# A two-layer hybrid decoder trunk: squares of three norms added on VectorE, and gate rows spread behind the first pair's four projections

## What was changed

- **Start.** TensorE multiplies block 6 itself instead of block 7; VectorE takes block 7.
- **Gate rows.** `between` comes after all four projections of the first delta pair. ScalarE's eight copies move into the first pair's `gdn_prepare`, behind the squares of q and k; the Sin stays ahead of the first copy of a projection. The first pair's head sums move from slot 9 to slot 4 and wait for all copies (`gates_ready` 2). VectorE no longer waits for the copies before the first convolution but where it reads them, and two small instructions of it come after `rows_done`.
- **Norm sums.** VectorE adds the eight squares in `rs[:, 1]` (`square_sum`, seven additions of 128x512), and TensorE makes one product with ones (`norm_sum`). In the output projections the additions are spread among the tiles; VectorE's blocks are due one tile earlier. In MLP 0 six of the eight squares, with their additions, come in the second half, the additions as hooks of units 21, 25 and 29.
- **Sums of the modulation.** Behind `o0` the sixteen columns become two phases of eight, one before and one after the norm's product. The sixteen columns that stood before unit 31 of MLP 0 stand before unit 16, their `mod_finish` in unit 17 instead of 30.
- **The loop** of `stream` is written out.

The diff, cut to its core:

```diff
...
-VEC_BLOCKS, START_SUMS = (0, 2, 3, 5, 6), (1, 0, 4, 2, 3, 7, 5, 6)
+VEC_BLOCKS, START_SUMS = (0, 2, 3, 5, 7), (1, 0, 4, 2, 3, 6, 5, 7)
...
-            def norm_sums(idx):
-                for k in range(KT):
-                    pe.wait_ge(sq_ready, (idx - 1) * KT + k + 1)
-                    m = mm(PS[:, 7, :], ones, sq[:, k % 2], k == 0, k == KT - 1)
-                    m.then_inc(sq_used, 1)
+            def norm_sum(idx):
+                pe.wait_ge(sq_used, idx * (KT - 1))
+                mm(PS[:, 7, :], ones, rs[:, 1]).then_inc(ss_out, 1)
...
-                at = SUM_SLOTS[rw]
+                at = SUM_SLOTS[rw] if rw or m > -2 else [4]
...
             def pairs(count, base, rw, sums, srcs, between, afterwards):
...
-                for _ in range(2 * KT):
+                for _ in range((2 if rw else 4) * KT):
...
             def gdn_sums(i):
...
+                if i == 0:
+                    pe.wait_ge(gates_ready, 2)
...
                     for j, (src, n) in enumerate(((rA, 8), (rB, 16))):
...
-                    if p >= GDN_PAIRS - 2:
-                        m.then_inc(rows_bc, 1)
-                pe.wait_ge(gates_ready, 2)
+                    m.then_inc(rows_bc, 1)
...
-            def stream(name, src, n, rows, wring, ready=None):
+            def stream(name, src, wring, idx, after):
...
+                for c in range(4):
+                    slot = c % 2
+                    pe.wait_ge(w_landed[slot], ((b + c) // 2 + 1) * 16)
+                    for mt in range(2):
+                        t = 2 * c + mt
+                        pe.wait_ge(tile_taken, t0 + t + 1)
+                        tile(t % 4, src, True, True, 0, slot, mt, None, wring).then_inc(tile_out, 1)
+                    mm(PS[0:1, 7, 0:1], ones1[:], ones1[:]).then_inc(w_used, 1)
+                for j, (acc, ready) in enumerate(after):
+                    mod_sums(acc, KT, ready, 5 - j)
+                    if j == 0:
+                        norm_sum(idx)
...
-            stream("o0", mix0, 4, 1, wrings[0])
-            mod_sums(macc2[:, EARLY_BLOCKS * 256:], 2 * (LAYER0_REST - EARLY_BLOCKS), 2, 5)
-            norm_sums(1)
+            stream("o0", mix0, wrings[0], 1, ((macc2[:, 8 * 256:], 2), (macc2[:, 4 * 256:], 2)))
             for u in range(UNITS):
...
-                if u == UNITS - 1:
-                    pe.wait_ge(mod_ready, 4)
+                if u == UP_UNITS:
+                    pe.wait_ge(mod_ready, 5)
...
-            pe.wait_ge(mod_ready, 5)
-            norm_sums(2)
+            pe.wait_ge(mod_ready, 6)
+            norm_sum(2)
...
-            stream("o1", hT, 4, 1, wrings[1])
-            mod_sums(macc1, 8, 6, 5)
-            norm_sums(3)
+            stream("o1", hT, wrings[1], 3, ((macc1, 6),))
...
-                do(ts(hgains[QK:QK + HALF], hgains[QK:QK + HALF], -1.0, None, ALU.mult))
-                do(dve.memset(tabq[0:C], 1.0))
...
-            dve.wait_ge(gates_ready, 2)
+            do(ts(hgains[QK:QK + HALF], hgains[QK:QK + HALF], -1.0, None, ALU.mult))
+            do(dve.memset(tabq[0:C], 1.0))
...
+                if i == 0:
+                    dve.wait_ge(gates_ready, 1)
+                if i == 1:
+                    dve.wait_ge(gates_ready, 2)
...
-            def out_projection(name, block, blocks):
+            def square_sum(idx, k):
...
+                dve.wait_ge(sq_ready, (idx - 1) * KT + k + 1)
+                do.tell(tt(rs[:, 1], sq[:, 0] if k == 1 else rs[:, 1], sq[:, k % 2], ALU.add),
+                        sq_used, (idx - 1) * (KT - 1) + k)
...
+            def out_projection(name, idx, block, blocks):
...
-                    while at < len(blocks) and at * 7 < len(blocks) * (j + 1):
+                    if j >= 2:
+                        square_sum(idx, j - 1)
+                    while at < len(blocks) and at * 6 < len(blocks) * (j + 1):
...
+                square_sum(idx, KT - 1)
...
                     for hook in hooks.get(v, ()):
...
-            out_projection("o0", rest_block, [(b, 2 if b == LAYER0_REST - 1 else None)
+            out_projection("o0", 1, rest_block, [(b, 2 if b == LAYER0_REST - 1 else None)
                                               for b in range(EARLY_BLOCKS, LAYER0_REST)])
-            mod_finish(0, 2, 24, 40, at=5)
+            mod_finish(0, 2, 32, 40, at=5)
...
+            mod_finish(0, 3, 24, 32, at=4)
...
-            hooks[10].append(lambda: mod_finish(0, 3, 40, 48))
-            hooks[UNITS - 2] = [lambda: mod_finish(1, 4, 0, 16)]
+            hooks[10].append(lambda: mod_finish(0, 4, 40, 48))
+            hooks[17] = [lambda: mod_finish(1, 5, 0, 16)]
+            hooks[21] = [lambda: square_sum(2, 1)]
+            for v, ks in ((25, (2, 3)), (29, (4, 5))):
+                hooks[v] = [lambda k=k: square_sum(2, k) for k in ks]
...
+            square_sum(2, KT - 2)
+            square_sum(2, KT - 1)
...
-            mod_finish(1, 5, 16, 32, at=5)
+            mod_finish(1, 6, 16, 32, at=5)
...
-            out_projection("o1", late_block, [(n,) for n in range(20, 24)])
-            mod_finish(1, 6, 32, 40, at=5)
+            out_projection("o1", 3, late_block, [(n,) for n in range(20, 24)])
+            mod_finish(1, 7, 32, 40, at=5)
...
-            def norm(idx):
-                if idx:
-                    act.preload_act_table_set(LN_TABLE)
-                for k in range(KT if idx else 0):
+            def squares(idx, first, last):
+                for k in range(first, last):
...
-                    elif idx:
+                    else:
...
-                        act.wait_ge(sq_used, (idx - 1) * KT + k - 1)
+                        act.wait_ge(sq_used, (idx - 1) * (KT - 1) + max(k - 2, 1))
...
+            def norm(idx, done=0):
...
-                    act.wait_ge(sq_used, idx * KT)
+                    if not done:
+                        act.preload_act_table_set(LN_TABLE)
+                    squares(idx, done, KT)
+                    act.wait_ge(ss_out, idx)
...
-            for p in range(GDN_PAIRS):
-                act.wait_ge(rows_bc, 2 if p == GDN_PAIRS - 1 else 1)
...
+            def copy_gates():
+                for p in range(GDN_PAIRS):
+                    act.wait_ge(rows_bc, p + 1)
+                    do(fn(Grow[:, p], PS[:, 2 * (p % 3), :], ACT.Copy))
+                    ins = fn(Brow[:, p], PS[:, 2 * (p % 3) + 1, :], ACT.Copy)
+                    if p in (0, GDN_PAIRS - 1):
+                        do.tell(ins, gates_ready, 1 if p == 0 else 2)
+                    else:
+                        do(ins)
...
                 for j, x in enumerate((qf, kf)):
...
+                if i == 0:
+                    copy_gates()
...
+                            q = (v - UP_UNITS) // 4
+                            if layer == 0 and q:
+                                if q == 1:
+                                    act.preload_act_table_set(LN_TABLE)
+                                squares(2, 2 * q - 2, 2 * q)
...
-            norm(2)
+            norm(2, KT - 2)
...
```

More of the change, by code:

```diff
@@ L266, in build @@
         vec, act_, pool_ = sem("vec_steps"), sem("act_steps"), sem("pool_steps")
-        sq_ready, sq_used, rstd_ready, h_ready = (
-            sem("sq_ready"), sem("sq_used"), sem("rstd_ready"), sem("h_ready"))
+        sq_ready, sq_used, ss_out, rstd_ready, h_ready = (
+            sem("sq_ready"), sem("sq_used"), sem("ss_out"), sem("rstd_ready"), sem("h_ready"))
         w_landed = [sem("w0_landed"), sem("w1_landed")]
@@ L547, in _, with mod_sums @@
             m.then_inc(mod_summed, 1)
-            def mod_sums(acc, n, phase, b=7):
-                pe.wait_ge(macc_ready, phase)
+            def mod_sums(acc, n, ready, b=7):
+                pe.wait_ge(macc_ready, ready)
                 for j in range(n):
@@ L943, in tile @@
                 return m
-            def stream(name, src, n, rows, wring, ready=None):
+            def stream(name, src, wring, idx, after):
                 b, t0 = BLK[name], TIL[name]
-                per = 2 * rows
-                with pe.Fori(0, n // per) as i:
-                    for s in range(per):
-                        slot, r = s % 2, s % rows
-                        pe.wait_ge(w_landed[slot], (i * (per // 2) + (b + s - slot) // 2 + 1) * 16)
-                        for mt in range(2):
-                            t = (s // rows) * 2 + mt
-                            if r == 0:
-                                pe.wait_ge(tile_taken, i * 4 + t0 + t + 1)
-                            m = tile(t, src, r == 0, r == rows - 1, r * KT, slot, mt, ready, wring)
-                            if mt == 1 and r < rows - 1:
-                                m.then_inc(w_used, 1)
-                            elif r == rows - 1:
-                                m.then_inc(tile_out, 1)
-                        if r == rows - 1:
-                            mm(PS[0:1, 7, 0:1], ones1[:], ones1[:]).then_inc(w_used, 1)
+                for c in range(4):
```

(14 more changed lines are left out.)

1 line of the change is left out of this document (removed).

## The computation

```python
def rms_norm(t):
    return t * lax.rsqrt(jnp.mean(t * t, axis=-1, keepdims=True) + EPS)
def adaln(t, shift, scale):
    return rms_norm(t) * (1 + scale[:, None, :]) + shift[:, None, :]
...
for layer in range(DEPTH):
    mod = cond @ w_mod[layer] + b_mod[layer]
    shift1, scale1, gate1, shift2, scale2, gate2 = jnp.split(mod, 6, axis=-1)
    h = adaln(x, shift1, scale1)
    y = mixer(h)     # layer 0: 8 gated delta heads and 8 latent attention heads; layer 1: 16 RWKV-7 heads
    x = x + gate1[:, None, :] * y
    h = adaln(x, shift2, scale2)
    x = x + gate2[:, None, :] * (jnp.square(jax.nn.relu(h @ w_up[layer])) @ w_down[layer])
```

## The kernel as it stood

| | |
|---|---|
| time, median of 3 runs | 2114.8 us (2114.75 to 2115.11) |
| the profiled execution's own time | 2111.39 us |
| its span, first to last instruction | 2109.3 us |
| TensorE busy | 1940.0 us (92%) |
| VectorE busy | 1225.8 us (58%) |
| ScalarE busy | 517.0 us (25%) |
| mean granted TensorE clock | 0.946 |
| chain that ended last, TensorE's share | 82% |

### Its profile

How to read it: one execution, slowest core, us unless ns; L and a number is a source line. 1 busy time by engine, 2 the same in 40 slices (tenths; PEclk the granted TensorE clock), 3 DMA queues, 4 the chain that set the end, 5 groups by cost and what they waited for, 6 DMA issues and landing times.

```text
span 2109.3 us, 38523 instructions
## 1 busy us (share of the span) xinstructions
PE 1940.0 (92%) x16313; PEld 1375.9 (65%) x16313; DVE 1225.8 (58%) x2181; ACT 517.0 (25%) x898; POOL 37.1 (2%) x48
## 2 busy tenths in 40 slices
PE   7898887876889999999999999999976989999998
PEld 6355555434448887888736666666664468888887
DVE  5355645437566878777464455655562357556663
ACT  3232213445222332000212223223222033320000
POOL 0000000000000000000000000000000000000000
PEclk7899998978999999999899999999997999999999
DMA  9111010011253665343111111010100514233222
GB/s 304 35 47 32 12 34 27 21 60 40 80 160 101 185 174 160 110 137 102 47 32 40 30 32 35 25 34 15 42 2 27 173 49 132 80 87 90 84 84 76
DMA packets 216851, 160.16 MB, mean 76 GB/s; under 512 B 12008, under 2 KB 205163, under 8 KB 216684
## 3 DMA queue, kind: packets, MB, share of 16 engines
q1 hardware_dynamic: 205804, 115.80, 19.5%
q0 software_dynamic: 10880, 41.95, 6.0%
HBM read 155.62 MB, written 2.10 MB: 75 GB/s over the span
## 4 chain that ended last, share of the span: by engine, by line
PE 82%; DVE 9%; ACT 5%; issue 2%; DMA 1%; SPq 1%; DVEq 0%; ACTq 0%
PE PS L503 82%; DVE arena L1196 1%; ACT arena L1870 1%; ACT hT L1689 1%; DMA arena<-in_w_mod_dram 1%; ACT arena L1884 1%; SPq L396 0%; DVE arena L1209 0%; ACT L1667 0%; DVE soft L1392 0%; DVE arena L1202 0%; DVE arena L1275 0%; DMA arena<-in_w_in_dram 0%; DVE arena L1286 0%; DVE arena L1635 0%
## 5 line engine op out<-in xcount | busy, mean ns | idle before, releaser
L503 PE MATMUL PS<-arena 64*64 64x64 f32 (+5 forms) x12440 | 1200.4, 280 | 97.2 <-DVE arena L1209 24.6
L503 PEld LDWEIGHTS PS<-arena 64*64 64x64 f32 (+2 forms) x12440 | 875.5, 151 | 448.1 <-issue 269.9
L503 PE MATMUL PS<-hT,arena 128*128 128x256 f32 (+3 forms) x1904 | 561.7, 449 | 30.4 <-ACT hT L1689 14.7
L503 PEld LDWEIGHTS PS<-hT,arena 128*128 128x128 f32 (+2 forms) x1904 | 361.4, 193 | 181.7 <-issue 126.0
L1477 DVE TENSOR_TENSOR arena<-arena,PS 128x256 f32<-128x256 f32 x280 | 117.8, 421 | 129.9 <-PE PS L503 124.5
L1912 ACT ACTIVATE arena<-arena 128x256 f32<-128x256 f32 x128 | 53.3, 417 | 256.6 <-DVE arena L1477 256.6
L1898 ACT ACTIVATE arena<-PS 128x256 f32<-128x256 f32 x40 | 15.4, 385 | 391.8 <-PE PS L503 391.8
L1089 DVE SCALAR_TENSOR_TENSOR arena<-arena,cond 128x256 f32<-128x256 f32 x216 | 104.7, 485 | 7.7
L1444 DVE TENSOR_TENSOR arena<-arena 128x512 f32<-128x512 f32 x64 | 44.3, 692 | 85.2 <-PE PS L503 82.2
L1209 DVE SCALAR_TENSOR_TENSOR arena<-arena,PS 128x64 f32<-128x64 f32 x84 | 23.6, 281 | 95.8 <-PE PS L503 94.3
L503 PE MATMUL PS<-sq,cst 128*128 128x512 f32 x136 | 72.6, 639 | 5.6 <-DVE sq L1630 4.0
(11 more groups left out here) (262 smaller groups left out, 1290.8 us busy)
## 6 DMA issues: line engine op xcount, KB each, us to landing
arena<-in_w_mod_dram POOLq DMA_DIRECT2D x40, 1024.0 KB, 6.8
arena<-in_w_up_dram SPq DMA_DIRECT2D x128, 256.0 KB, 4.5
arena<-in_w_down_dram SPq DMA_DIRECT2D x128, 256.0 KB, 3.8
arena<-in_w_mod_dram SPq DMA_DIRECT2D x8, 1024.0 KB, 12.1
arena<-in_w_in_dram SPq DMA_DIRECT2D x16, 512.0 KB, 3.9
arena<-in_w_out_dram SPq DMA_DIRECT2D x4, 1024.0 KB, 6.3
arena<-in_rwkv_w_r_dram SPq DMA_DIRECT2D x8, 512.0 KB, 4.2
arena<-in_rwkv_w_k_dram SPq DMA_DIRECT2D x8, 512.0 KB, 4.2
```

The source lines that it names most:

```text
L503: return pe.matmul(o, l, r, start=first, stop=last)
```

## Forecast, written ahead of the run

TensorE, busy 1940.0 us, was taken as the bound. Terms 9.6 + 1.5 + 8.0 + 6.9 + 0 + 3.0 + 6.3 = 35.3 off the profiled 2111.4 gave 2076.1, plus 3.4 for the median: 2079.5 us, range 2071 to 2091.

## Measured

New time over old: 0.9836, so faster.

| | before | after |
|---|---|---|
| time, median of the runs in alternation | 2114.95 us (2114.75 to 2116.52, 4 runs) | 2081.48 us (2076.42 to 2086.09, 4 runs) |
| the profiled execution's own time, its span | 2111.39, 2109.3 | 2076.42, 2074.3 |

The ratio is 0.9836, 95% interval 0.9813 to 0.9859: faster by 1.6%. The prediction was 2079.5 (2071 to 2091). The profiled span fell by 35.0 us, and the sum had been 35.3.

The account below looks back on a forecast made before the run.

Parts of the forecast that it names:

- start: Start of the kernel: TensorE taking block 6 in place of block 7 is worth 0, no wait there worth taking.
- gates: Gate rows, first delta pair: third projection follows the second at once, Ln starts earlier; gain 9.6 us, bounds 6.1 to 13.7.
- clock kept behind `decayed`: First pair: with TensorE's 5.20 us gap nearly closed, its clock may stay up afterwards; gain 1.5 us, bounds 0 to 2.1.
- norm 1: Behind `o0`: one square, addition and product remain after the last tile; gain 8.0 us, bounds 5.0 to 8.2.
- columns at unit 16 and 31: MLP 0: sixteen columns leaving unit 31 gain 6.9 us (4.7 to 6.9); at unit 16, 0 (-1.6 to +2.2).
- norm 2: End of MLP 0: norm 4.1 us earlier, but sixteen columns may hold the first lora product; gain 3.0, bounds 1.5 to 4.1.
- norm 3: Behind the last write of x at 1687.50: norm at 1693.4 against 1699.83; gain 6.3 us, bounds 5.3 to 6.4.
- all at half: Gate rows' lower bound: TensorE's steps (7.0) and head sums (3.5) at half clock, Ln at 106.5, gain 6.1 us.
- gates late: Rival: spreading, copies and head sums' wait form the new chain, gap only moves; total gain 24 to 30, 2088; chance 0.14.
- no effect of the additions: Rival: the norms' products prove hidden, only gates and columns count, gain 18, 2097 us; chance 0.01.
- the clock stays up everywhere: Rival, whole kernel: TensorE's clock stays up and the terms' upper ends come true, 2071 us; chance 0.06.
- slower: Rival, MLP 0 units 21, 25, 29: hooks hold VectorE for ScalarE's squares, then TensorE waits; up to 2118 us; chance 0.04.

Follow-up runs that it names:

- again: The changed kernel once more, nothing edited: 2076.3 to 2077.4 us four times and 2086.5 once, ratio 0.9839; the traced execution took 2077.37 us.
- slot 9 run: The changed kernel with the first pair's head sums back in slot 9 instead of slot 4: 2082.57 us, ratio 0.9844.
- again2: Another trace of the changed kernel, nothing edited: 2088.52 us.

## Review

### Why the prediction was right, point by point

The terms are those of the sum; measured is how far the profile after is ahead of that of before, place by place, and beside it the same for the second trace of the changed kernel (`again`, 2077.37).

| term | predicted | measured | in `again` | from (profile after) |
|---|---|---|---|---|
| start | 0 | -0.9 | 0.0 | first projection 56.77, then 57.69 |
| gates | 9.6 | 10.0 | 8.9 | `decayed` 9.13 earlier, and 0.9 for the start |
| clock kept behind `decayed` | 1.5 | 2.6 | 1.6 | 11.75 ahead at `o0` (551.82, then 540.07) |
| norm 1 | 8.0 | 7.8 | 7.8 | 622.19, then 602.67: 19.5 ahead |
| columns at unit 16 and 31 | 0 + 6.9 | 2.2 + 6.9 | 2.2 + 6.9 | 28.65 ahead in unit 31 (1024.14, then 995.49) |
| norm 2 | 3.0 | 2.5 | 2.5 | 31.15 ahead behind the lora products |
| RWKV heads | 0 | -2.2 | -1.9 | 28.9 ahead at the last tile of `o1` (1687.50, then 1658.59) |
| norm 3 | 6.3 | 6.1 | 6.1 | 35.0 ahead (1699.83, then 1664.86) |

- **Start.** Worth 0, as said. The -0.9 of the profile after belongs to its execution: the low clock at the start of the kernel ended at 51.9 in it and at 49.8 in `again`, with the same instructions.
- **Gates.** Right by its own steps: fourth projection at 85.4 for 84.8, copies done at 97.7 for 97.3, Ln at 103.48 for 102.9, `decayed` at 114.65 for 114.1. The start was 0.9 later, and 0.3 of it was won back, since the four projections took 27.7 for my 28.0. The first six products of the spreading took 6.54 for 7.46, the clock falling 4.2 into them and not 3.2, but that won nothing: the last two waited 0.74 for ScalarE's copy. The bound "all at half" was not that: with the spreading at half clock as well (10.5 for 7.46) the gain would have been near 3.3, not 6.1. No trace came near it. The rival "gates late" is out: Ln was released by TensorE's sums.
- **Clock behind `decayed`.** The direction was right, and in the profile after the size is the term most short: 2.6, over the upper bound of 2.1 too, against 1.6 in `again`. The clock was 1.00 in the whole stretch after it, and some more came in the next pairs. The slot 9 run isolates it from the other side (1.7).
- **Norm 1.** Right, and the run with TensorE's eight square products shows that the additions carry it; so the rival "no effect of the additions" is out. In the slower pattern norm 1 gave less: 6.0 in the traces of the old start order and of `again2`. VectorE's last block ended at 594.4 and the tile behind it followed at once, with a slack of 0.2. The run without gates shows that this slack is no property of the change: with a block that landed 1.9 later against the tiles the norm gives 4.6.
- **The columns.** 6.9 was read off right, but it was not a property of the place. It was 4.7 of pushing back and 2.2 of low clock; the run with the columns back at unit 31 paid 3.6 there. The rest depends on when the clock falls. At unit 16 the trace gave the upper end, +2.2, and by luck: I had tied that figure to a clock that stays up, and it fell behind the columns, from 809.7 to 813.1. The fall was shorter than the one that I had priced at -1.6, it lay in part in the wait for the token sums, and the rest of the unit then ran at 1.00. In the slower pattern the low stretch there was 6.8 long (815.5 to 822.3 with the old start order) and the term +0.5, near my 0. The Trainium skill's page "TensorE: Matmul & The Clock Gate", Part 1, lets the gate follow how busy the engine has been. By that rule the clock would have stayed up at unit 16, and the trace does not agree: TensorE was busy 4.20 of 4.20 there, and 10.50 of 10.50 in the stretch ahead of it (795.0 to 805.5), and the clock fell all the same. At norm 2 it was busy 6.60 of 6.60 at 0.50, but there a wait of 2.70 stood ahead, and the clock had fallen at 1007.7, 0.7 behind the end of that wait. In the run with TensorE's eight square products, with no wait ahead of the columns of norm 2, it stayed at 1.00 under them; so the wait may have its part in it at norm 2, and can't have it at unit 16. By the same page's account the phase of the gate against the program differs from run to run. No run here shows what decides.
- **Norm 2.** The mechanism was right, that the columns hold the first lora product: 6.83 where I had 5.9 as worst case. The runs without and with split columns confirmed it, and showed that only about 1 of the 2 us comes through.
- **RWKV heads.** Not in the sum. No edit is there; the granted clock over a matching stretch of 160 us was 0.88 before and 0.87 after, with one more low stretch. The loss is in the neighbours' traces too (1.9 in `again`, 2.5 without the gates, 3.1 with the gates alone); that the clock made it is read from the traces, and no run isolates it. It took back most of what two terms were too small by, 2.2 and 1.1. The sum is as close as 0.3 because of that, not because each term is. This is also why "the clock stays up everywhere" did not come true.
- **The median.** I added 3.4 for how the median of before stood to its profile. The changed kernel's executions at high clock stand at 2076.3 to 2078.2, and the median of 2081.48 comes from two at 0.941 among four. That term had no mechanism behind it, and the one that exists, worth up to 10, was in no rival.
- **Hooks.** VectorE never waited for ScalarE in units 21, 25 or 29; the "slower" rival has no trace at all.

### What to carry to other kernels

Count what stands in TensorE's queue between the last input of a norm and its root: one addition on an idle engine for each tile, and one product, took 6.0 and 6.1 us out of two norms and 3.5 out of the third, of which 2.0 came back, and the products that don't feed the norm belong behind it or into a wait that another engine sets anyway. Price such a move by the work's own length at full clock, and hold whatever the low clock added as a chance term of both signs: here 3.8 came between two traces of like pattern, and 5.3 more in the profile after. Before trusting a single profiled time to a fifth of a per cent, list the granted clock of all executions, and compare traces of the same pattern.

### What the runs showed of the hardware that I had not expected

- **One program, two clock patterns.** With the same instructions and data, the time in which TensorE was granted 1.2 GHz summed to 215.6 us in the profile after and to 249.7 in that of `again2`; the second took 12.2 us longer. The kernel before has it too: at clock 0.946 it took 2110.7 to 2113.4, at 0.943 to 0.945 2114.3 to 2117.4, at 0.940 2125.3 to 2126.1. Between different kernels the mean clock says less: the one with TensorE's square products took 2088.4 at 0.952.
- **The same sixteen one-column products** (TensorE busy without a break) took 3.63 us at 1.00 before unit 16 and unit 31, 4.19 before unit 16 with the old start order, 4.80 in the earlier trace rows, 6.83 at 0.50 behind norm 2's wait of 2.70, and 3.63 there when eight square products went straight before.
- **ScalarE's table load** between Ln and Exp took 1.28 us with no gap on either side (at norm 1 Ln at 599.86, load at 600.57, Exp at 601.86): half of the 2.63 from the start of Ln to the end of Exp.
